# Transposing normalised rows by DMA instead of by TensorE in an encoder layer on eight cores

### What is the reference?

```python
def rms_norm(x, g):
    xf = x.astype(jnp.float32)
    y = xf * lax.rsqrt(jnp.mean(xf * xf, axis=-1, keepdims=True) + EPS)
    return (y * g.astype(jnp.float32)).astype(x.dtype)
...
h = h + 0.5 * swiglu(rms_norm(h, ffn1_norm[l]), ffn1_w_gate[l], ffn1_w_up[l], ffn1_w_down[l])   # D_FF = 2816
u = rms_norm(h, mix_norm[l]) @ w_in[l]            # 1024 -> 512 q, 128 k, 128 v, 512 pool channels
...
a = window_attention(q, k, v, sink_logits[l])     # +-128 tokens
p = multiscale_pool(pc, pool_w[l], pool_scale[l])
h = h + jnp.concatenate([a, p], axis=-1) @ w_out[l]
h = h + 0.5 * swiglu(rms_norm(h, ffn2_norm[l]), ffn2_w_gate[l], ffn2_w_up[l], ffn2_w_down[l])
return rms_norm(h, final_norm)
```

### Which lines change?

The identity matmuls of the norm steps are gone. SyncE issues one DMA transpose per tile and use from XN (128 x 1024 bf16) to XNT or XNTB (128 x 8 x 128), 96 in all, in its queue with the weight loads; it waits for the rows, and for the readers of the destination. Three semaphores, one for each XN buffer, count the landed transposes. The gain moves: for the two FFNs VectorE multiplies XNT in place ("gain"), the first three tiles of a pass together and each later tile alone; for the projection it multiplies the weight WIN once, on its 1024 input channels. Flips take no PSUM bank any more, and the first gate matmul of a pass waits for "gain".

```diff
--- before.py
+++ after.py
@@ -110,8 +110,21 @@
 
 def norm_steps(t, use, at, lag=1.0):
 
-    return [(at, ("sq", t, use)), (at + lag, ("rstd", t, use)), (at + lag + 0.5, ("xn", t, use)),
-            (at + 2.5 * lag + 1.0, ("flip", t, use))]
+    s = PASSES.index((use // 2, (t if use else max(0, t - 1)) // 4))
+    own = pass_tiles(s)
+    out = [(at, ("sq", t, use)), (at + lag, ("rstd", t, use)), (at + lag + 0.5, ("xn", t, use)),
+           (at + lag + 0.6, ("flip", t, use))]
+    if use != 1:
+        for lo, hi in gain_runs(s):
+            if own[hi - 1] == t:
+                out.append((at + 2.5 * lag + 2.0, ("gain", s, lo, hi)))
+    return out
+
+
+def gain_runs(s):
+
+    n = len(pass_tiles(s))
+    return [(0, 3)] + [(i, i + 1) for i in range(3, n)]
 
 
 def proj_steps(t, at):
@@ -175,6 +188,8 @@
             yield ("rstd", t - 1, 0)
             yield ("xn", t - 1, 0)
             yield ("flip", t - 1, 0)
+            if t - 1 >= 2:
+                yield ("gain", 0, 0 if t == 3 else t - 1, t)
     for n in range(1, 4):
         yield ("load_gu", n)
     for s in range(NPASS):
@@ -275,13 +290,13 @@
                 mid_turns += 1
                 turn[s + (kv,)] = (bank, taken[bank])
                 taken[bank] += 1
-        elif kind in ("flip", "proj", "heads", "turn", "attn", "pool_d", "pool_y", "out"):
+        elif kind in ("proj", "heads", "turn", "attn", "pool_d", "pool_y", "out"):
             bank = 4 + mid_turns % 4
             mid_turns += 1
             turn[s] = (bank, taken[bank])
             taken[bank] += 1
         count(kind, s)
-    xn_flips = [("flip",) + s[1:] for s in STEPS if s[0] == "xn"]
+    gains = [s for s in STEPS if s[0] == "gain"]
     gates = [s for s in STEPS if s[0] == "gate"]
     xs_tiles = [s[1] for s in STEPS if s[0] == "load_xs"]
 
@@ -375,6 +390,8 @@
         summed_dve = sem("summed_dve")
         power_set, summed, eased, rooted, normed = [sem(n) for n in ("power_set", "summed", "eased", "rooted", "normed")]
         tanh_done = sem("tanh_done")
+        turned = [sem(f"turned{i}") for i in range(3)]
+        gained, win_gained = sem("gained"), sem("win_gained")
         rope_terms, roped = sem("rope_terms"), sem("roped")
         sink_set, least_done, exp_done = sem("sink_set"), sem("least_done"), sem("exp_done")
         rden_done, prob_done = sem("rden_done"), sem("prob_done")
@@ -466,6 +483,10 @@
             s = first_pass_of(t) if use == 0 else second_pass_of(t)
             li = pass_tiles(s).index(t)
             return XNT[s % 2][:, :, li * 128:(li + 1) * 128]
+
+        def row_turned(t, use):
+            k = nth("xn", t, use) - 1
+            return turned[k % 3], 16 * (k // 3 + 1)
 
         def psb(*key):
             return PS[bank(*key)][:].bitcast(BF16)
@@ -483,9 +504,8 @@
                         if gi == 0:
                             e.wait_ge(*gu_ready(n))
                         if c == 0:
-                            use = 2 * PASSES[ps][0]
-                            for t in pass_tiles(ps)[o // 128:(o + nn) // 128]:
-                                e.wait_ge(*free("flip", t, use))
+                            e.wait_ge(gained, max(gains.index(("gain", ps, lo, hi)) + 1
+                                                  for lo, hi in gain_runs(ps) if lo < (o + nn) // 128))
                     if turn[s][1]:
                         e.wait_ge(*turns_before(*s))
                     for k in range(8):
@@ -505,23 +525,13 @@
                                      rhs=WD[:, ci, nh * 512:(nh + 1) * 512], start=(ci == 0),
                                      stop=(ci == len(BLOCKS[b]) - 1))
                     i.then_inc(psum_full[bank(*s)], 1)
-                elif kind == "flip":
-                    _, t, use = s
-                    e.wait_ge(normed, nth("xn", t, use))
-                    if turn[s][1]:
-                        e.wait_ge(*turns_before(*s))
-                    to = psb(*s)
-                    for k in range(8):
-                        i = e.transpose(out=to[:, k * 128:(k + 1) * 128],
-                                        in_=XN[:, (nth("xn", t, use) - 1) % 3, k * 128:(k + 1) * 128], identity=IDB[:])
-                    i.then_inc(psum_full[bank(*s)], 1)
                 elif kind == "proj":
                     _, t, part = s
                     o, nn = ((0, 288), (288, 480), (768, 512))[part]
                     if part == 0:
-                        e.wait_ge(*free("flip", t, 1))
+                        e.wait_ge(*row_turned(t, 1))
                         if t == 0:
-                            e.wait_ge(win_in, 16)
+                            e.wait_ge(win_gained, 1)
                     e.wait_ge(*turns_before(*s))
                     for k in range(8):
                         i = e.matmul(out=PS[bank(*s)][:, 0:nn], lhsT=XNTB[:, t % 2, k, :], rhs=WIN[:, k, o:o + nn],
@@ -640,7 +650,7 @@
                     _, t, use = s
                     k = nth(*s) - 1
                     if k >= 3:
-                        e.wait_ge(*full(*xn_flips[k - 3]))
+                        e.wait_ge(turned[k % 3], 16 * (k // 3))
                     e.wait_ge(rooted, nth("rstd", t, use))
                     e.activation(out=XN[:, k % 3, :], in_=rows(t, use), func=AF.Copy,
                                  scale=RS[:, use, t:t + 1]).then_inc(normed, 1)
@@ -699,7 +709,13 @@
             terms = 0
             for s in STEPS:
                 kind = s[0]
-                if kind == "up":
+                if kind == "load_const" and s[1] == 2:
+                    e.wait_ge(win_in, 16)
+                    for k in range(8):
+                        i = e.tensor_scalar(out=WIN[:, k, :], in0=WIN[:, k, :], scalar1=GFM[:, 1, k:k + 1],
+                                            scalar2=None, op0=ALU.mult)
+                    i.then_inc(win_gained, 1)
+                elif kind == "up":
                     _, ps, c, gi = s
                     o, nn = pass_groups(ps)[gi]
                     g = ("gate", ps, c, gi)
@@ -733,11 +749,19 @@
                                            scalar=1.0 / D, in1=rows(t, use).rearrange("p (a b) -> p a b", a=2),
                                            op0=ALU.mult, op1=ALU.mult,
                                            accum_out=SS[:, use, t:t + 1]).then_inc(summed_dve, 1)
-                elif kind == "flip":
-                    _, t, use = s
-                    e.wait_ge(*full(*s))
-                    e.tensor_tensor(out=flip_to(t, use), in0=psb(*s).rearrange("p (k t) -> p k t", k=8),
-                                    in1=bc(GFM[:, use, :], 2, 128), op=ALU.mult).then_inc(psum_free[bank(*s)], 1)
+                elif kind == "gain":
+                    _, ps, lo, hi = s
+                    use = 2 * PASSES[ps][0]
+                    for t in pass_tiles(ps)[lo:hi]:
+                        e.wait_ge(*row_turned(t, use))
+                    if hi - lo == 1:
+                        to = XNT[ps % 2][:, :, lo * 128:hi * 128]
+                        e.tensor_tensor(out=to, in0=to, in1=bc(GFM[:, use, :], 2, 128), op=ALU.mult).then_inc(gained, 1)
+                    else:
+                        for k in range(8):
+                            to = XNT[ps % 2][:, k, lo * 128:hi * 128]
+                            i = e.tensor_scalar(out=to, in0=to, scalar1=GFM[:, use, k:k + 1], scalar2=None, op0=ALU.mult)
+                        i.then_inc(gained, 1)
                 elif kind == "proj" and s[2] == 0:
                     t = s[1]
                     if t == 0:
@@ -924,6 +948,18 @@
                     e.wait_ge(*wd_ready(n))
                     e.dma_start(out=wd_b[0][chunks[0] * 128:(chunks[-1] + 1) * 128, :].rearrange("(c p) n -> p c n", p=128),
                                 in_=WD[:, 0:len(chunks), :]).then_inc(wd_kept, 16)
+                elif kind == "flip":
+                    _, t, use = s
+                    if use == 1:
+                        if t >= 2:
+                            e.wait_ge(*full("proj", t - 2, 2))
+                    else:
+                        ps = first_pass_of(t) if use == 0 else second_pass_of(t)
+                        if ps >= 2 and t == pass_tiles(ps)[0]:
+                            e.wait_ge(*full(*last_up(gu_number(ps - 2, NCH - 1))))
+                    e.wait_ge(normed, nth("xn", t, use))
+                    e.dma_start_transpose(out=flip_to(t, use), in_=XN[:, (nth("xn", t, use) - 1) % 3, :]).then_inc(
+                        row_turned(t, use)[0], 16)
                 elif kind == "load_const" and s[1] == 3:
                     e.dma_start(out=COS[:], in_=cos_d).then_inc(tables_in, 16)
                     e.dma_start(out=SIN[:], in_=sin_d).then_inc(tables_in, 16)
```

### Where does the old version spend its time?

The page is one execution under the profiler, slowest core; times in us unless marked ns, Lnnn a source line. Parts: engine busy times, 40 slices in busy tenths (PEclk is TensorE's granted clock), DMA queues, the critical chain, the costliest instruction groups (busy, mean ns, idle before and its releaser), DMA issues.

```text
span 2471.8 us, 39414 instructions; the slowest of 8 cores (2442.4 to 2471.8 us)
## 1 busy us (share of the span) xinstructions
PE 2309.7 (93%) x12708; PEld 1124.9 (46%) x12708; DVE 1383.2 (56%) x2385; ACT 801.0 (32%) x1538; POOL 261.8 (11%) x519
## 2 busy tenths in 40 slices
PE   6997999999999897999999999999999989999997
PEld 4553444444444443444444444444444445544443
DVE  3454664466544575456754476645764466657644
ACT  2212441234421343223432144312442234434311
POOL 2211111211111200001000010001000010000101
PEclk9998999999999999999999999999999999999998
DMA  8899656876988879555235442354424452333353
GB/s 157 155 180 210 116 99 127 153 223 145 176 199 171 195 163 149 182 166 177 93 106 178 144 171 97 109 170 152 164 90 141 158 198 88 112 102 108 113 174 111
DMA packets 122100, 366.04 MB, mean 148 GB/s; under 512 B 11632, under 2 KB 12144, under 8 KB 121328
## 3 DMA queue, kind: packets, MB, share of 16 engines
q0 software_dynamic: 41440, 138.82, 29.5%
q1 hardware_dynamic: 80464, 224.70, 28.0%
HBM read 425.22 MB, written 51.38 MB: 193 GB/s over the span
## 4 chain that ended last, share of the span: by engine, by line
PE 76%; DMA 10%; DVE 5%; issue 4%; ACT 3%; POOL 1%; DVEq 0%; ACTq 0%; SPq 0%; POOLq 0%
PE ps L492 38%; PE ps L504 24%; PE ps L527 5%; PE ps L613 4%; DMA WD<-wd 3%; DMA WGU<-wgu1b 3%; DMA WGU<-wgu 2%; PE ps L561 1%; DVE P L789 1%; PE ps L515 1%; DVE XNTB L739 1%; DMA wd1b<-WD 1%; PE ps L549 1%; ACT P L675 1%; PE ps L573 1%
## 5 line engine op out<-in xcount | busy, mean ns | idle before, releaser
L492 PE MATMUL ps<-XNT,WGU 128*128 128x512 bf16 (+2 forms) x5984 | 1286.9, 370 | 29.2 <-DMA WGU<-wgu1b 16.3
L492 PEld LDWEIGHTS ps<-XNT,WGU 128*128 128x128 bf16 x5984 | 577.0, 98 | 638.7 <-issue 65.1
L504 PE MATMUL ps<-WD,HID 128*128 128x512 bf16 x2816 | 642.4, 382 | 6.2 <-DMA WD<-wd 5.1
L630 ACT ACTIVATE TH<-ps 128x512 f32<-128x512 f32 (+1 forms) x374 | 213.3, 570 | 1067.3 <-PE ps L492 1067.3
L725 DVE SCALAR_TENSOR_TENSOR H<-ps,H 128x512 f32<-128x512 f32 x512 | 350.3, 690 | 237.0 <-PE ps L504 236.4
L708 DVE SCALAR_TENSOR_TENSOR SG<-TH,ps 128x512 bf16<-128x512 f32 (+1 forms) x374 | 244.4, 654 | 421.4 <-ACT TH L630 420.5
L504 PEld LDWEIGHTS ps<-WD,HID 128*128 128x128 bf16 x2816 | 270.9, 98 | 330.5 <-issue 26.5
L713 DVE TENSOR_TENSOR HID<-ps,SG 128x512 bf16<-128x512 f32 (+1 forms) x374 | 247.0, 660 | 178.1 <-PE ps L492 156.5
L675 ACT ACTIVATE P<-SC,NM 128x385 bf16<-128x385 f32 (+1 forms) x256 | 154.1, 605 | 201.8 <-DVE NM L779 201.2
L858 POOL TENSOR_SCALAR SS<-SS 128x1 f32<-128x1 f32 x128 | 36.3, 284 | 1470.9 <-ACT JUNK L637 1465.4
L527 PE MATMUL ps<-WIN,XNTB 128*128 128x288 bf16 (+2 forms) x768 | 153.7, 348 | 26.6 <-DVE XNTB L739 26.6
(11 more groups left out here) (59 smaller groups left out, 1019.3 us busy)
## 6 DMA issues: line engine op xcount, KB each, us to landing
WGU<-wgu2b SPq DMA_DIRECT2D x138, 512.0 KB, 3.6
WGU<-wgu1b SPq DMA_DIRECT2D x121, 512.0 KB, 4.0
WGU<-wgu POOLq DMA_DIRECT2D x93, 512.0 KB, 9.6
WD<-wd2b SPq DMA_DIRECT2D x63, 512.0 KB, 4.5
WD<-wd1b SPq DMA_DIRECT2D x56, 512.0 KB, 4.8
WD<-wd POOLq DMA_DIRECT2D x41, 512.0 KB, 9.7
out<-H POOLq DMA_DIRECT2D x32, 512.0 KB, 5.3
H<-x POOLq DMA_DIRECT2D x27, 512.0 KB, 7.9
```

The source lines that it names most:

```text
L492: i = e.matmul(out=PS[bank(*s)][:, 0:nn], lhsT=w[:, 0 if kind == "gate" else 1, k, :], rhs=XNT[ps % 2][:, k, o:o + nn], start=(k == 0), st ...
L504: i = e.matmul(out=PS[bank(*s)][:], lhsT=HID[:, hid_slot(ps, c), li * 128:(li + 1) * 128], rhs=WD[:, ci, nh * 512:(nh + 1) * 512], start=( ...
L630: e.activation(out=TH[:, k % 2, 0:nn], in_=PS[bank(*s)][:, 0:nn], func=AF.Tanh, scale=0.5).then_inc(tanh_done, 1)
```

### How long did it take before?

| | before |
|---|---|
| median of 3 runs (range) | 2621.29 us (2480.62 to 2816.48) |
| time of the profiled execution; its span on the slowest core | 2480.62 us; 2471.8 us |
| cores, shortest to longest span | 2442.4 to 2471.8 us |
| TensorE matmul busy | 2309.7 us (93%) |
| VectorE busy | 1383.2 us (56%) |
| ScalarE busy | 801.0 us (32%) |
| GpSimd busy | 261.8 us (11%) |
| DMA moved in packets | 366.04 MB |
| chain that ended last | TensorE 76%, DMA 10%, VectorE 5%, issue 4% |

### What was predicted before the run?

TensorE was taken to bound the kernel where the change acts (486.12 of 500 us later on). From 2480.62 us, -42 - 17 + 19 + 5 + 12 = -23 gave 2458, taken as 2452 us, between 2390 and 2580.

### What happened to the run time?

The edit cost 6.7% of the run time.

The changed kernel is slower: the ratio to the kernel before is 1.0667, with a 95% interval of 1.0641 to 1.0693. Its fastest runs took 2641.30 and 2643.70 us, those of before 2477.83 and 2480.62 us.

The account below looks back on a forecast made before the run.

Parts of the forecast that it names:

- the term for contention: Between 500 and 1000 us, DMA 0.82 busy: transposes and weight loads delay each other, adding an estimated 12 us.
- The removed work: On TensorE, 768 identity matmuls go, eight per tile at 0.44 us; 96 tiles make 42 us saved.
- The 17 us of idle time: TensorE idle before the identity matmuls, 68.5 us, mostly on ScalarE's normalised rows: an estimated 17 us goes for good.
- The landing of 4 to 6 us: Each 256 KB transpose in SyncE's queue: estimated 4 to 6 us, against 4.0 us for a 512 KB transfer.
- The strongest way to the other side: Transposes occupy DMA engines 10 us or more each, weight loads come late: about 2600 us; slower by over 2% had 0.25.
- The boundary term: Second FFN's last tile before its pass: wait of 2.59 us becomes about 5, 2.4 more on 8 boundaries, 19 us.
- The start: At the kernel's start, added transpose latency loses an estimated 5 us.
- VectorE was put down as off the path: VectorE no longer reads 1222 ns from PSUM per tile; freeing banks sooner takes the forecast from 2458 to 2452 us.

### Why was the prediction wrong?

The prediction said 2452 us, between 2390 and 2580; the changed kernel took 2641.3 us, 6.7% more than the kernel before. The main cause of the loss: in passes 0 to 5 the transposes share the DMA engines with the transfers that cast the weights, and land in 11.0 us at the median and 34.4 at worst, against 3.5 us once the casts are over; engines that work in order pass the delay on to TensorE. A tile is late in two ways. Its 1024 packets of 256 bytes take turns with the larger ones of the casts (between 112 and 128 us 908 against 955 packets), and it stands in SyncE's queue behind weight loads that are late beside the casts too (at worst 31 us before its first packet, then 3 us to move). These passes took 175.0 us more, the ten behind them 7 us less. With the casts left out from pass 1 on, passes 1 to 15 took 11.8 us less with the transposes than without (2230.5 against 2242.3 us), and only pass 0, which kept its casts, lost 28.8 us.

Point by point:

- The step that failed is the term for contention: transposes and weight loads were said to delay each other by 12 us in all, read off a DMA share of 0.82. In its place stand the 175.0 us by which passes 0 to 5 were longer, with their part of the saved work already taken off. A busy share tells how much capacity is left, not how long a small transfer waits for its turn. Between 112 and 128 us the casts started 955 packets and the transposes 908, and 0.22 MB took the 16 us.
- The removed work, 42 us of TensorE time for 96 tiles, was rightly read. What the sum left out is that the time came back through the clock. TensorE was busy 2306.5 us without the 768 matmuls and 2309.7 us with them, which had made 61.9 us of that. The remaining matmuls took the difference, 58.7 us more, at a mean granted clock of 0.943 in place of 0.983 on the slowest core: after stops of about 7 to 14 us the matmuls ran at 1.2 GHz for some time (eight in 3.38 us instead of 1.89 us). The 17 us of idle time that were to go for good were not measured by themselves.
- The landing of 4 to 6 us was taken for the whole kernel from the median of weight loads. It holds for the quiet half (3.5 us at the median) and even as the median of all 96 (4.7 us for one destination, 4.6 us for the other). A median over the kernel hides the half that matters: 11.0 us, up to 34.4 us, where casts run.
- The strongest way to the other side named transposes that hold the DMA engines for 10 us each, with weight loads late behind them, at about 2600 us. That its time came near is in part luck, for the mechanism was another. A transpose does not occupy the engines for 10 us: its packets took 1.95 us of all 16 engines per tile (98,304 packets, 186.9 us in all), and between 112 and 128 us, while a tile was late, its queue had a tenth of the engines' time (10.7%). And at the worst landing the order was the reverse, the transpose behind the weight loads.
- The boundary term, 19 us on 8 boundaries for the last tile's late gain, was too large for the quiet half. There TensorE waited for that gain six times, 1.9 to 3.2 us each, where it had waited 2.59 us for the rows; what remained of waiting moved to the first projection, 6.6 to 9.1 us in four of the passes.
- The start was expected to lose 5 us. The first gate matmul came at 27.0 us, where it had come at 23.3 us.
- VectorE was put down as off the path, and 6 us were taken off the sum because it would empty PSUM banks sooner. Its work did get cheaper, 1322.2 against 1383.2 us, but its place in the order put it on the path: at one gain it stood for 31.59 us for a tile of the next pass, with full PSUM banks behind it, and TensorE stood for 13.61 us.

That the transposes and not the gains made the loss is shown by a kernel with the gains as changed and the identity matmuls put back: 0.9918 of the time before (0.9892 to 0.9943). That another queue is no cure is shown by the transposes in ScalarE's queue, where they stand behind nothing but each other: 1.1059 (1.1019 to 1.1099), with a median landing of 12.9 us in passes 0 to 5. Why this was slower than the shared queue stays open; ScalarE was held for 27.6 us at one issue.

How the loss divides was tried with plain copies of the same 256 KB at the same place. With 2048 bytes to a packet the kernel took 1.0231 of the time before (1.0192 to 1.0270), with 256 bytes for two thirds of the tiles 1.0504 (1.0475 to 1.0533), with the transposes 1.0667. So about a third of the loss falls on any transfer at this place, 2.7 points more come with the packets of 256 bytes, and the last 1.6 points are the transposition itself together with the 256-byte packets of the remaining third; these two weren't taken apart. No run gives the transposes a queue without weight loads and leaves ScalarE free, so how much of the loss the place behind weight loads makes stays open. Nor was it tried which part of the casting traffic (loads that cast, recasts from HBM to HBM, stores) weighs most in passes 1 to 5.

The Trainium skill's page "Advanced Engine Details and Errata" states, under "X-Bar Transpose (TRN2)", that transposing DMAs are as fast as regular ones. The trace nearly agrees where the regular copy also moves in packets of 256 bytes: behind the casts the least landing was 3.0 us against 2.9 us, in pass 0 the median was 21.4 against 22.0 us. It differs for a regular copy in packets of 2048 bytes, which landed in 2.3 us at least behind the casts and in 8.4 us at the median in pass 0. A 256-byte packet took a median of 18 ns in either kind, a 2048-byte packet of the same queue 84 ns, so that the small ones take 1.7 times as long per byte.

### What carries over to other kernels?

A DMA on a path with little slack is to be priced by its number of packets, by what its own queue holds ahead of it and by what else is in the engines at that moment, not by its bytes and its median over the kernel: find the stretches in which another queue moves large packets, and read the landings there alone, those of the weight loads before the change as well (they landed after 39.7 us there, and their buffers hid most of it). A wait in an engine's program order delays everything behind it, so a late transfer that only the next pass needs should not be awaited ahead of the work that frees PSUM banks. Work taken off a matmul-bound engine pays only if no stop takes its place, since a stop costs its own length and, as here, a lower clock after it.

### What did the runs show of the hardware?

- Two queues with work started packets in equal numbers: 955 and 908 in 16 us beside casting loads (transposes in the other queue), 166 and 161 in 28 us beside recasts (weight loads in the other queue). In the first stretch the queue with 256-byte packets moved 0.22 MB, the other 2.89 MB. With the transposes in ScalarE's queue, and so three queues at work, the counts of 29 us were not equal (2120, 758 and 43).
- The issue of a transpose takes 1.22 us of the issuing engine when nothing is in the way, against 0.47 us for a plain copy of the same tile in 2048-byte runs and 0.60 us in 256-byte runs. It took up to 28 us in passes 0 to 5, and in those 28 us SyncE issued nothing else.
- With the DMA share at 0.42 to 0.54 a tile lands in 3.5 us (median) from the issue, and the change is then worth a gain: 7 us over ten passes, and 11.8 us over fifteen when the casts are gone.
